# A two-layer hybrid decoder step on one core: cross attention reordered, cached pages loaded by two queues, five other edits

## The diff under test

It makes seven edits. (1) In cross attention the samples' softmax weights are turned and placed before the prompt's first two heads are turned, and the first four samples' cached values are multiplied before those heads' values; the split of the first XO unit moves ahead of the samples' normalisation on DVE, and ACT splits the second XO unit after the samples' outputs. (2) From the second sample on, POOL loads the first eight natural pages of a sample and SP the other eight. (3) The sums of the memory's squares (first layer) go one pair later on PE, DVE and ACT. (4) In the first layer one weight split moves into the norm, between its mean and its root. (5) PE multiplies a tile of ones 14 times at the start. (6) The output is stored in four pieces, each after its part. (7) In the gated linear attention, the products with the state come before the others.

```diff
+def natural_by_pool(l, b):
+    first, half = 16 * PAGES, 8 * PAGES
+    layer = first + half * (B // 2 - 1) if b % 2 == 0 else half * (B // 2)
+    return l * layer + (first if b % 2 == 0 else half) + half * (b // 2)
+def natural_by_sp(l, b):
+    uses = B // 2 - 1 if b % 2 == 0 else B // 2
+    return 8 * PAGES * (l * uses + (b // 2 if b % 2 == 0 else b // 2 + 1))
...
 # SP: pages
+                at["lat_used"].free()
                 for b in range(B):
...
                         sp.dma_start(latT[:, pg, :], src[:, 0:256]).then_inc(lt_in[pg // 4], 16)
+                        if b and pg in (13, 15):
+                            if pg == 13:
+                                sp.wait_ge(sems["lat_used"], at["lat_used"].free())
+                            for pn in range(8, 12) if pg == 13 else range(12, PAGES):
+                                sp.dma_start(lat[:, b % 2, pn, :], pages[bass.ds(at_page[pn] * DEPTH + l, 1), :, 256:544]
+                                             .rearrange("a p n -> p (a n)")).then_inc(lat2_in[b % 2], 16)
...
 # SP: output
-            sp.wait_ge(sems["x_new"], 3 * DEPTH + 1)
-            sp.dma_start(o_y, xT[:, :, :]).then_inc(y_out, 16)
-            sp.wait_ge(y_out, 16)
+            for k in range(0, KD, 2):
+                sp.wait_ge(sems["x_part"], 3 * KD * DEPTH + k + 2)
+                sp.dma_start(o_y[:, k:k + 2, :], xT[:, k:k + 2, :]).then_inc(y_out, 16)
+            sp.wait_ge(y_out, 16 * (KD // 2))
...
 # POOL
                     wait_ge(sems["lat_used"], at["lat_used"].free())
-                    load(at_page, b % 2, range(PAGES))
+                    load(at_page, b % 2, range(PAGES // 2))
                     maximum()
...
 # ACT
-                        if mem and l == 0 and pair == 6:
+                        if mem and l == 0 and pair == 7:
                             power(P, NM + 2)
...
-                            act.wait_ge(lat_in[b % 2], 16 * PAGES * (l * (B // 2) + b // 2 + 1))
+                            act.wait_ge(lat_in[b % 2], natural_by_pool(l, b))
+                            if b:
+                                act.wait_ge(lat2_in[b % 2], natural_by_sp(l, b))
...
                 split_heads((0, 1))
-                split_units(2, hi_xo)
+                split_units(1, hi_xo)
                 split_heads((2,))
                 act.wait_ge(sems["xo_ready"], l + 1)
                 f(hi_out[:, :, TP:T], mix[:, :, TP:T], ACT.Copy).then_inc(sems["op_hi"], 1)
+                split_units(1, hi_xo)
                 split_heads((3,))
...
 # DVE
-            def norm_x():
+            def norm_x(his=None):
                 wait("mean_ready")
                 step(v.tensor_scalar(m[:, 0:T], ps[:, 4, 0:T], 1 / D, EPS, ALU.mult, ALU.add))
-                refine(P, T, rB[:, :])
+                tell("moment")
+                if his:
+                    split_unit(his)
+                newton(P, T, rB[:, :])
...
                     for k in range(KD):
                         x_sum(k)
-                    split_unit(hi_in)
-                norm_x()
+                    norm_x(hi_in)
+                else:
+                    norm_x()
...
+                        elif n == 6:
                             if mem and l == 0:
                                 freed(v.tensor_scalar(m[:, 0:NM + 2], tile()[:, 0:NM + 2], 1 / D, EPS, ALU.mult, ALU.add))
                                 tell("moment")
-                        elif n == 6:
                             if mem:
                                 split_unit(hi_mk)
...
                 raw_scores((2, 3))
-                turned((0, 1))
-                maxima_of((2, 3))
                 t = tile()[:, 0:256].rearrange("p (n h j) -> p n h j", n=2, h=H)
                 for h in range(H):
                     ins = v.tensor_copy(hot_diag[h], t[:, :, h, 0:B])
...
                 tell("hot_p")
+                turned((0, 1))
+                maxima_of((2, 3))
                 shares((2, 3))
                 attended((0, 1))
                 turned((2, 3))
                 low_heads((0, 1))
+                split_unit(hi_xo)
                 wait("xv_sum")
                 step(v.reciprocal(xs_den[:, :], xs_den[:, :]))
                 step(v.tensor_scalar(xsO, ps[:, 6, 0:256], xs_den[:, :], None, ALU.mult))
                 tell("xs_out")
-                split_unit(hi_xo)
                 attended((2,))
...
 # PE
             pe.wait_ge(pool_step, 1)
+            for _ in range(14):
+                mm(ps[:, 7, 0:P], ones[:, :], ones[:, :], start=True, stop=True)
...
                 def gla_out(gla_t, k):
+                    for c in range(1, 4):
+                        o = k * TP + 64 * c
+                        mm(gla_t[:, o:o + 64], S[:, c - 1, P * k:P * k + P], gates[:, L_QD, 64 * c:64 * c + 64], start=c == 1, stop=False,
+                           skip_group_check=True)
                     for c in range(4):
                         o = k * TP + 64 * c
-                        if c:
-                            mm(gla_t[:, o:o + 64], S[:, c - 1, P * k:P * k + P], gates[:, L_QD, 64 * c:64 * c + 64], start=True, stop=True)
...
                 def values(b):
                     wait("dec_exp")
-                    pe.wait_ge(lat_in[b % 2], 16 * PAGES * (l * (B // 2) + b // 2 + 1))
+                    pe.wait_ge(lat_in[b % 2], natural_by_pool(l, b))
+                    if b:
+                        pe.wait_ge(lat2_in[b % 2], natural_by_sp(l, b))
...
-                            if mem and l == 0:
-                                wait("ssum_ready")
-                                ...
+                        if n == 6 and mem and l == 0:
+                            wait("ssum_ready")
+                            ...
...
                 raw_scores((2, 3))
-                turned((0, 1))
                 wait("xs_exp")
                 t = bank()
                 for n in range(2):
                     ins = nc.tensor.transpose(t[:, P * n:P * n + P], xsP[:, P * n:P * n + P], ident)
                 ready(ins)
-                wait("x_t")
-                attended((0, 1))
+                turned((0, 1))
...
                 wait("hot_p")
                 sample_values(range(SLOTS))
+                wait("x_t")
+                attended((0, 1))
                 turned((2, 3))
```

More of the change, by code:

```diff
@@ L284, in decoder @@
         lat_in = [sem(f"lat_in{s}") for s in range(2)]
+        lat2_in = [sem(f"lat2_in{s}") for s in range(2)]
         half_in, x_in = sem("half_in"), [sem(f"x_in{a}") for a in range(2)]
@@ L350, in _ @@
                 sp.sem_inc(passed["sp"], 1)
-                sp.wait_ge(lat_in[(B - 1) % 2], 16 * PAGES * (l * (B // 2) + (B - 1) // 2 + 1))
+                sp.wait_ge(lat_in[(B - 1) % 2], natural_by_pool(l, B - 1))
+                sp.sem_inc(passed["sp"], 1)
+                sp.wait_ge(lat2_in[(B - 1) % 2], natural_by_sp(l, B - 1))
                 sp.sem_inc(passed["sp"], 1)
@@ L643, in keys @@
                                 act.wait_ge(gvs_out, 16 * (l + 1))
-                            act.wait_ge(lat_in[b % 2], 16 * PAGES * (l * (B // 2) + b // 2 + 1))
+                            act.wait_ge(lat_in[b % 2], natural_by_pool(l, b))
+                            if b:
+                                act.wait_ge(lat2_in[b % 2], natural_by_sp(l, b))
+                                act.sem_inc(passed["act"], 1)
                             f(krN[:, :, :], lat[:, b % 2, :, 256:288], ACT.Copy)
@@ L1621, in gla_out @@
                             ins = mm(gla_t[64 * j:64 * j + 64, o:o + 64], gvn[0:64, c, 64 * h:64 * h + 64], att[0:64, c, 64 * h:64 * h + 64],
-                                     start=c == 0, stop=True, skip_group_check=True)
+                                     start=False, stop=True, skip_group_check=True)
                     return ins
@@ L1793, in values @@
                     wait("dec_exp")
-                    pe.wait_ge(lat_in[b % 2], 16 * PAGES * (l * (B // 2) + b // 2 + 1))
+                    pe.wait_ge(lat_in[b % 2], natural_by_pool(l, b))
+                    if b:
+                        pe.sem_inc(passed["pe"], 1)
+                        pe.wait_ge(lat2_in[b % 2], natural_by_sp(l, b))
                     t = bank()
@@ L1841, in keys @@
                                 values(b - 1)
-                            if mem and l == 0:
-                                wait("ssum_ready")
[L1845 to L1849, removed]
+                        if n == 6 and mem and l == 0:
+                            wait("ssum_ready")
+                            t = bank()
+                            mm(t[:, 0:NM], ones[:, :], ssm, start=True, stop=True)
+                            for a in range(2):
+                                ins = mm(t[:, NM + a:NM + a + 1], ssm[:, P * a:P * a + P], ones[:, 0:1], start=True, stop=True)
+                            ready(ins)
                         fill(b, n)
```

## What the kernel has to compute

```python
def _cross_attend(h, mem_k, mem_v, w_xq, g_xq, w_xo):
    B, T, _ = h.shape
    q = _rmsnorm((h @ w_xq).reshape(B, T, XA_HEADS, XA_HEAD), g_xq)
    s = jnp.einsum('bthd,bnhd->bhtn', q, mem_k, preferred_element_type=jnp.float32) * (XA_HEAD ** -0.5)
    p = jax.nn.softmax(s, axis=-1).astype(mem_v.dtype)
    o = jnp.einsum('bhtn,bnhd->bthd', p, mem_v)
    return o.reshape(B, T, XA_HEADS * XA_HEAD) @ w_xo

def _layer(x, mem_k, mem_v, ...):
    h = _rmsnorm(x, norm_mix)
    ...                       # projections, latent attention over pages, gated linear attention, pooling
    x = x + mix @ w_out
    x = x + _cross_attend(_rmsnorm(x, norm_xa), mem_k, mem_v, w_xq, g_xq, w_xo)
    hm = _rmsnorm(x, norm_mlp)
    x = x + jnp.square(jax.nn.relu(hm @ w_ff1)) @ w_ff2
    return x, latent_new, k_rope, gla_s, u_ext[:, -POOL_BUF:]

for l in range(DEPTH):
    mk, mv = _memory_kv(mem_prompt, norm_mem[l], w_xk[l], w_xv[l], g_xk[l])
    y_p, ... = _layer(y_p, mk, mv, ...)                              # prompt: memory computed here
    y_s, ... = _layer(y_s, cache_mem_k[:, l], cache_mem_v[:, l], ...)  # samples: memory from the cache
```

## Baseline

| | |
|---|---|
| time, median of 3 runs | 1236.15 us (1232.76 to 1238.52) |
| time of the profiled execution | 1237.98 us |
| its span in the trace | 1235.8 us |
| PE busy | 1194.3 us (97%) |
| PE weight loads busy | 1080.2 us (87%) |
| DVE busy | 795.0 us (64%) |
| ACT busy | 507.2 us (41%) |
| POOL busy | 199.1 us (16%) |
| read from memory | 239.50 MB, 200 GB/s over the span |

### Profiler output for the unedited kernel

One profiled execution on the slowest core, in us unless ns is written; L12 is line 12 of the kernel. 1 busy time (PEld: TensorE's weight loads), 2 busy tenths in 40 slices (PEclk: granted clock), 3 DMA queues, 4 the chain that ended last, 5 costly groups with the idle time before them and its releaser, 6 DMA issues.

```text
span 1235.8 us, 23860 instructions
## 1 busy us (share of the span) xinstructions
PE 1194.3 (97%) x9164; PEld 1080.2 (87%) x9164; DVE 795.0 (64%) x1343; ACT 507.2 (41%) x923; POOL 199.1 (16%) x342
## 2 busy tenths in 40 slices
PE   6999999989999999999999999999999989999998
PEld 6977877879997899999999777777998969999998
DVE  6577676686755776654455857766767567766441
ACT  5232433354442555544332324244344344655331
POOL 2262432510000000000014632343000000000000
PEclk9899999999999999999998999999999999999999
DMA  9534765754579545445474556567445983555452
GB/s 368 200 94 149 228 187 170 243 187 142 217 297 363 193 167 193 174 174 199 174 255 154 181 158 180 168 204 248 172 150 203 362 353 137 174 189 182 175 189 81
DMA packets 76623, 248.28 MB, mean 201 GB/s; under 512 B 11440, under 2 KB 46592, under 8 KB 56416
## 3 DMA queue, kind: packets, MB, share of 16 engines
q1 hardware_dynamic: 61120, 195.13, 44.5%
q0 software_dynamic: 13424, 45.47, 11.4%
q10 hardware_dynamic: 1968, 6.18, 1.3%
HBM read 239.50 MB, written 7.46 MB: 200 GB/s over the span
## 4 chain that ended last, share of the span: by engine, by line
PE 77%; DVE 9%; DMA 4%; ACT 3%; issue 3%; PEld 2%; POOLq 0%; DVEq 0%; POOL 0%; SPq 0%; PEldq 0%; ACTq 0%
PE ps L1504 49%; PE ps L1513 19%; DMA ring<-in_units 4%; DVE ring_r L797 2%; PE ps L1799 2%; PEld ps L1504 2%; PE ps L1962 1%; DVE ssn L1141 1%; DVE xg_r L813 1%; DVE rB L820 1%; ACT big_r L477 1%; DMA big<-in_pages 1%; ACT qkA L477 1%; ACT xg L477 1%; PE ps L1838 0%
## 5 line engine op out<-in xcount | busy, mean ns | idle before, releaser
L1513 PE MATMUL ps<-wuq_b,latT 128*128 128x260 f32 x1024 | 248.8, 394 | 2.9 <-ACT sc L477 2.9
L1504 PE MATMUL ps<-qkA_r,ring_r 128*128 128x264 f32 x864 | 248.6, 288 | 0.0
L1513 PEld LDWEIGHTS ps<-wuq_b,latT 128*128 128x128 f32 x1024 | 193.4, 194 | 47.4 <-issue 13.3
L398 POOL DMA_DIRECT2D big<-in_pages x256 | 138.7, 542 | 210.4 <-DVEq L761 180.2
L1504 PEld LDWEIGHTS ps<-qkA_r,ring_r 128*128 128x128 f32 x864 | 166.2, 192 | 0.0
L1504 PE MATMUL ps<-big_r,ring_r 128*128 128x264 f32 x512 | 145.5, 284 | 0.0
L797 DVE TENSOR_TENSOR ring_r<-ring,latT_r 128x2048 fp32r<-128x2048 f32 x41 | 94.0, 2292 | 58.6 <-ACT latT_r L477 57.8
L477 ACT ACTIVATE latT_r<-ring 128x2048 fp32r<-128x2048 f32 (+1 forms) x43 | 80.6, 1875 | 103.1 <-DMA ring<-in_units 103.1
L1504 PE MATMUL ps<-xg_r,latT_r 128*128 128x264 f32 (+1 forms) x384 | 110.3, 287 | 0.0
L477 ACT ACTIVATE qkA<-ps 128x512 f32<-128x512 f32 x86 | 51.0, 594 | 140.1 <-PE ps L1513 139.8
L1504 PE MATMUL ps<-qkA_r,latT_r 128*128 128x264 f32 x320 | 93.7, 293 | 9.7 <-DVE xg_r L813 9.4
(11 more groups left out here) (378 smaller groups left out, 2818.1 us busy)
## 6 DMA issues: line engine op xcount, KB each, us to landing
ring<-in_units SPq DMA_DIRECT2D x133, 1024.0 KB, 4.8
big<-in_pages POOLq DMA_DIRECT2D x256, 144.0 KB, 3.3
latT<-in_pages SPq DMA_DIRECT2D x256, 128.0 KB, 2.8
big<-in_units SPq DMA_DIRECT2D x12, 1024.0 KB, 10.1
mat<-in_mats POOLq DMA_DIRECT2D x2, 2048.0 KB, 12.1
mat<-in_units SPq DMA_DIRECT2D x4, 1024.0 KB, 7.9
xg<-in_memt SPq DMA_DIRECT2D x2, 1024.0 KB, 6.2
out_mk<-latT ACTq DMA_DIRECT2D x2, 1024.0 KB, 4.2
```

The lines of the kernel that those rows point to most:

```text
L398: pool.dma_start(lat[:, s, pg, :], pages[bass.ds(at_page[pg] * DEPTH + l, 1), :, 256:544] .rearrange("a p n -> p (a n)")).then_inc(lat_in[ ...
L1504: ins = mm(out, a(i, k), b(j, k), start=first and k + n == 0, stop=last and k == KD - 1 and n == 2)
L1513: ins = mm(out, a, b, start=i == 0, stop=i == len(pairs) - 1)
```

## Forecast, written ahead of the run

The prediction took PE, busy for 97% of the span, to bound the kernel, so edits win only where PE waits. Its terms summed to 8.5 us saved, giving 1227.6 us, range 1220.5 to 1233.5.

## On the chip

New time over old: 0.9857, so faster.

| | before | after |
|---|---|---|
| median, first comparison (5 executions each) | 1236.15 us | 1218.83 us (1214.15 to 1225.52) |
| ratio, 95% interval | | 0.9857 (0.9828 to 0.9886) |
| median, second comparison (17 and 6 executions) | 1236.12 us | 1222.34 us (1219.94 to 1225.11) |
| ratio, 95% interval | | 0.9878 (0.9851 to 0.9905) |
| profiled execution / its span | 1237.98 / 1235.8 us | 1225.52 / 1223.5 us |

The changed kernel is 17.3 us faster by the first comparison and 13.8 us by the second. The profiled execution after is the slowest of its five, so the two traces differ by only 12.3 us.

The account below looks back on a forecast made before the run.

Parts of the forecast that it names:

- The linear attention's order: Gated linear attention, products with the state put before the others: claimed to gain nothing.
- Cross attention: Cross attention, cached values multiplied earlier to shorten PE's wait for the mixed operand: 1.6 us a layer, 3.2 in all.
- The products of ones: Kernel start, 14 products quicken PE's first unit, but the sums on DVE set the norm: gain nothing.
- Pages: Natural page loads, half issued by SP instead of POOL, shortening PE's 3.8 us wait in four places: 2.7 us back.
- Start: Kernel start, the 2.29 us split runs beside ACT's root instead of ahead of the norm: about 0.9 us.
- End: Behind the last addition, 4.5 us, mostly the store; a quarter of it left after the change: saves 1.7 us.
- The memory's squares: Sums of the memory's squares, moved within a stretch where DVE is full: claimed to gain nothing.
- The way to slower: SP's buffer wait delays transposed pages, 1 us in each of 14 samples: about 1241.6 us; chance of slower 0.06.

## Looking back

### Why the prediction fell short

Forecast were 1227.6 us and a range of 1220.5 to 1233.5; measured were 1218.8 us, and 1222.3 us in a second comparison. The direction was right, the gain was 17.3 or 13.8 us and not 8.5. The gain has no single cause; three edits make most of it. Put into the kernel before one at a time, the reordered cross attention gave the most, 5.9 us, the products of ones 4.5, the linear attention's new order 3.6, and the divided page loads 1.9; the store in four pieces gave 2.0 us in the trace. These sum to 17.9 us; each of the four medians is uncertain by some 3 us, so the sum fits both measurements. The largest errors were two terms set to nothing, 4.5 and 3.6 us, and a sum that held waits only and no clock, 2.7 us.

- **The linear attention's order was put down as nothing. This step failed.** I saw the same products in another order. The kernel before alternated between products on a 64x64 tile and on the full array; sorted, the same 22 products took 1.32 us and not 2.14. Alone it took 1232.5 us against 1236.1. The Trainium skill, page "TensorEngine Tiling (Array Packing)", section "Key Properties", says that changing the tiling mode drains the engine, and the trace agrees, with 0.82 us saved where seven runs of one form became two. No run separates the drain from the products' other change, that one no longer adds at once to what another just wrote.
- **Cross attention, forecast 3.2 us from waits. The waits gave about that; the clock, at which the sum put nothing, was left out.** PE's wait of 2.6 and 1.9 us before the output weights went away, and a wait of 1.3 us for the prompt's first heads in each layer. In their place PE waits 0.7 us for the samples' weights, 0.9 us for the samples' normalised output behind the split, and for the fourth unit of cached values, which had not landed when its product came up earlier: 1.4 and 1.7 us in one trace of the changed kernel, 0.6 and 0.7 in another. In the mean of eight stages with either order PE's idle time fell from 4.6 to 3.2 us, which is 2.8 us in two layers. The stage fell by more, from 61.2 to 59.2 us, 4.0 us in two layers. The rest goes with falls of the granted clock: five of eight stages with the old order hold one, one of eight with the new. In the worst, behind 2.75 us of idle time, the clock went to 1.2 GHz and lost 3.4 us; behind 2.73 us in another kernel it did not fall. Reordered alone, the kernel took 1230.2 us, 5.9 us less, at a mean granted clock of 0.9894 against 0.9869.
- **The products of ones were put down as nothing, since the sums on DVE set the norm.** The reason given is right: DVE began the first normed tile at 25.42 us with them and 25.47 without. The result is wrong: alone they made the kernel 4.5 us faster (1231.6 us, interval 1.8 to 7.4 us), and without them the changed kernel took 1225.1 us. The gain lies behind the start, with a mean granted clock 0.002 higher. Between 945 and 1031 us the trace with them gained 5.3 us, where the kernel before shows two falls of the clock and this one none. That the ones keep the clock up there is not shown.
- **Pages, forecast 2.7 us.** Right in mechanism: the landing of the last page left the chain, and PE's wait fell from 3.8 to 1.5 us. Alone it gave 1.9 us by the medians and 0.9 by the ratio, with an interval that reaches from 4.1 us gained to 2.5 lost.
- **Start, forecast 0.9 us from running the split beside the root.** It gave 0.1 to 0.2: the next matmuls began at 25.85 to 25.97 us in three traces against 26.05. The norm's first step now waits 0.96 us for the mean from PE, which the split had covered before, and the split of 2.29 us outlasts the root, so the norm still ends behind it.
- **End, forecast 1.7 us.** It was 2.0: the time behind the last addition fell from 4.5 to 2.5 us.
- **The memory's squares, put down as nothing: right.** They were not run alone, but the traces show it. PE's wait of 1.4 us for them went away, a wait of 1.1 us came in its place, and from the pair of pages ahead of them to the next projection passed 14.4 us before and after.
- **The way to slower**, transposed pages held up behind SP's wait for a buffer, did not come about: no wait of PE for them stands in the list.

The Trainium skill, page "TensorE: Matmul & The Clock Gate", section "What's actually happening", describes the engine's clock as a gate that is throttled by default and released by activity. The trace agrees where PE stood idle for 2.75 us and the granted clock was 0.50 in the next stretch; after 2.73 us in another kernel it stayed at 1.00.

### What to carry to other kernels

A wait of the tensor engine can cost more than its length: 2.75 us of idle time were followed by 3.4 us lost at the lower clock, so the wait to remove first is the one behind which the granted clock falls. The order of products on different tile sizes is to be counted: sorted by tile, 22 products took 1.32 us and not 2.14. And an operand that is wanted earlier must also land earlier: in the changed kernel 0.6 to 1.7 us a layer came back as a wait for it.

### What was not expected of the hardware

- The scatter of executions follows the clock. In 46 executions of the kernel before, 0.001 of mean granted clock goes with 1.15 us of span; the five of the changed kernel in the first comparison run from 1212.2 us at 0.994 to 1223.5 us at 0.987. A single trace of a kernel is therefore worth some 5 us either way, and edits of 2 to 5 us need both the executions' scatter and the stretch in the trace.
- The clock shown at the very start does not match the matmuls: in the kernel before the profile grants 1.00 from 8 to 14 us, but its matmuls take 0.42 us each until 14.2 us, the time they take at 0.50 elsewhere. The clock record of that trace begins at 14.4 us, and what lies ahead of it counts as 1.00.
- Where products of ones ended 1.0 to 1.4 us before the first real product, the products behind that one took 0.28 to 0.29 us and not 0.42, and in all three traces with them the clock fell between 26 and 32 us, which it did in none of the five without.
